# Mixer A: tables loaded in four steps and turned two later in the values' bank, heads ahead of rotation on VectorE, outputs rounded from the bank

## The chip, the cores and the metric

The kernel runs on one core of a Trainium2 chip. The time is that of one execution on the device, in microseconds; a verdict goes by the median of several executions. TensorE (PE in the rows) multiplies, its weight loads are PEld, VectorE is DVE, ScalarE is ACT, SyncE is SP and here only issues DMAs.

## What is computed

Two blocks of layers in fp32 on 256 tokens of width 2048. The change is in the first mixer of the first block, a grouped attention with 16 query heads and 4 key/value heads of 128, in which q and k are normed per head and rotated:

```python
def mixer_a(h, w_qkv, w_o, q_gain, k_gain):
    qkv = h @ w_qkv
    q, k, v = ...                      # 16, 4 and 4 heads of 128
    q = axial_rope(rms_norm(q, q_gain))
    k = axial_rope(rms_norm(k, k_gain))
    logits = einsum('bqkgd,bskd->bkgqs', q_blk, k) * scale
    p = softmax(logits)
    o = einsum('bkgqs,bskd->bqkgd', p, v)
    return o @ w_o
```

## The kernel before

Every fp32 product is made of three products of rounded parts (fp32r): high by high, high by low, low by high. A weight is streamed in units of 1 MB (128 x 2048). For each unit SP issues a load into one of five raw buffers, ScalarE rounds it (`split_high`), VectorE subtracts (`split_low`), and TensorE uses it in one **step**. A load is issued when the step five units earlier has ended, so the issues mark the ends of steps: the load issued first in step s of SP's loop goes out as TensorE ends step s.

Mixer A is the first stage: steps 0 to 23 make k, v and four slabs of q (four units each), steps 24 to 39 the output product. A step's products are 24 of 128x512. Each engine runs a loop over the steps with code in a fixed order, and nothing but semaphores ties the engines together.

Around the products TensorE has other work, at the start of a step:

- **Jobs** (`pe_jobs`, A_JOB_AT): four transposes each of the normed and rotated k or q, in steps 7, 8, 15, 16, 19, 20, 23, 24, 26, 27, in bank 3. Each waits for `rotated`, that is until VectorE's `dve_rotate` has done both halves of the slab. The halves of slab g are at steps 4g+5 and 4g+6; those of the last slab (g = 5) both at step 25.
- **Tables** (`Tables`): small tables of later stages. `load` issues 52 small DMAs into the scratch `y`, `turn` transposes or multiplies them in a bank in six parts, `take` copies each part out on VectorE, `store` writes the bias rows to memory. The attention outputs overwrite that scratch, so head 0's output waits for `stored`.
- **Heads** (`pe_heads`, A_SCORE_AT): head n has its score in step s (steps 16 to 23 one head each, 24 to 27 two each), its transposes (L1263) in s+1, its output product with v (L1273) in s+2. VectorE takes the score's maximum (L1475, L1478), ScalarE the exponential (L1363), VectorE scales it (L1488, L1491), ScalarE copies the transposed probabilities (L1352). The output: VectorE copies it from bank 2 to `out` (L1468), ScalarE rounds it (L1358), VectorE subtracts (L1483).

On VectorE the order of a step is: `dve_take` of a slab (steps divisible by 4), rotation, tables, heads, low split of unit s+2. On ScalarE: job copy, high split of unit s+2, heads, and in steps divisible by 4 the squares and a root for the norm (`act_sizes`), which rotation needs.

Of the kernel before, what the change touches and what calls it, by code (L numbers as in the profile page):

```python
# [21 lines left out]
F32 = mybir.dt.float32  # L22
# [5 lines left out]
P = 128  # L28
# [672 lines left out]
class Tables:  # L701
# [45 lines left out]
        sp.wait_ge(self.c.stored, 16)  # L747

    def turn(self, pe, k):
        c, bank = self.c, self.c.bank[3]  # L750
        if k == 0:
            pe.wait_ge(self.loaded, 16 * len(self.transfers()))
            for i in range(2):
                pe.transpose(bank[:, i * P:i * P + 68], self.small_rows[:, i, :], c.ident[0:68, 0:68])
            ins = pe.transpose(bank[:, 2 * P:2 * P + 2 * CHUNKS], self.bias_rows[:, :], c.ident[0:2 * CHUNKS, 0:2 * CHUNKS])
        elif k < 3:
            pe.wait_ge(self.taken, 2 + 2 * (k - 1))
            for a in range(4):
                ins = pe.transpose(bank[:, a * 2 * FFC:(a + 1) * 2 * FFC], self.conv_rows[:, k - 1, a, :],
                                   c.ident[0:2 * FFC, 0:2 * FFC])  # L760
        else:
            pe.wait_ge(self.filled, 1)
            pe.wait_ge(self.taken, 6 + k - 3)
            g = k - 3
            ins = pe.matmul(bank[0:B_HEADS, :], self.table[:, g * B_HEADS:(g + 1) * B_HEADS], self.hot[:, g, :],
                            start=True, stop=True)
        ins.then_inc(self.turned, 1)
# [2 lines left out]
        dve.memset(self.table[32:33, :], 1.0).then_inc(self.filled, 1)  # L770

    def take(self, dve, k):
        c, bank = self.c, self.c.bank[3]
        dve.wait_ge(self.turned, k + 1)
        if k == 0:
            for i in range(2):
                dve.tensor_copy(c.small[i][:, :], bank[:, i * P:i * P + 68])
            rows = bank[:, 2 * P:2 * P + 2 * CHUNKS].rearrange("p (l k) -> p l k", l=2)
            dve.tensor_scalar(c.bcol[:, :, 0:8], rows[:, :, 0:8], P ** -0.5, None, ALU.mult).then_inc(self.taken, 1)
            dve.tensor_copy(c.bcol[:, :, 8:CHUNKS], rows[:, :, 8:CHUNKS]).then_inc(self.taken, 1)  # L780
        elif k < 3:
            dve.tensor_copy(c.conv[k - 1][:, :, :],
                            bank[:, 0:8 * FFC].rearrange("p (a k) -> p a k", a=4)).then_inc(self.taken, 2)
        else:
            dve.tensor_copy(self.rows[:, k - 3, :], bank[0:B_HEADS, :]).then_inc(self.taken, 1)
# [271 lines left out]
class MixerA:  # L1057
# [4 lines left out]
    def __init__(self, c, consts, scratch, sb):  # L1062
        self.c, self.consts, self.scratch = c, consts, scratch
        self.k, self.v = sb("k", [P, TB, 512]), sb("v", [P, TB, 512])
        self.q = [sb(f"q{i}", [P, TB, 512]) for i in range(2)]
        self.k_t, self.q_t = sb("k_t", [P, A_KV, S]), sb("q_t", [P, 8, S])
        self.tab, self.gains = sb("rope_tab", [P, 2, TB, P]), sb("rope_gain", [P, 2, P])
        self.tab_gain = sb("tab_gain", [P, 2, 2, TB, P])
        self.part, self.squares = sb("part", [P, 4, P]), sb("squares", [P, P])
        self.stat = sb("stat", [P, 2, TB, 5, 4])  # L1070
        self.prob, self.prob_t = sb("prob", [P, 2, TB, S]), sb("prob_t", [P, 2, TB, S])
        self.top, self.neg, self.tot, self.rec = (sb(n, [P, 2, TB]) for n in ("top", "neg", "tot", "rec"))
        self.out = sb("out", [P, 2, S])
        self.gain_rows, self.late_rows = sb("gain_rows", [2 * KT, P]), sb("late_rows", [5 * KT, P])

    def run(self, enter, leave):
# [4 lines left out]
        with st:  # L1081
# [5 lines left out]
                sem(x) for x in ("taken", "summed", "rooted", "rotated", "jobs", "jobs_taken", "own"))  # L1087
            self.scored, self.masked, self.exped, self.weighted, self.turned, self.copied = (
                sem(x) for x in ("scored", "masked", "exped", "weighted", "turned", "copied"))
            self.valued, self.gated, self.rounded, self.lowered = (sem(x) for x in ("valued", "gated", "rounded", "lowered"))  # L1090
            self.tables = Tables(c, self.consts, self.scratch, sem)
            block = st.enter_context(c.nc.Block())

# [44 lines left out]
    def sync(self, sp):  # L1138
# [19 lines left out]
        for s in range(A_STEPS + KT):  # L1158
            load_unit(c, sp, self.u0 + s + RAW)
            if s == 3:  # L1160
                sp.wait_ge(c.x_squared, 8)
            if 3 <= s < 9:
                self.tables.load(sp, s - 3, 6)
            if s == 15:
                self.tables.store(sp)


# [46 lines left out]
    def pe_out(self, pe, j):  # L1214
# [7 lines left out]
        if j == 8:  # L1222
            pe.wait_ge(self.masked, A_HEADS)
            pe.wait_ge(self.copied, A_HEADS)
            pe.wait_ge(self.gated, A_HEADS)
            pe.wait_ge(self.jobs_taken, len(A_JOB_AT))
        pe.wait_ge(c.w_low, u + 1)
        wh, wl = split_view(c, u)
# [7 lines left out]
    def pe_jobs(self, pe, s):  # L1236

        c = self.c
        for i in self.jobs_at(s):
            g, job = self.job(i)  # L1240
            pe.wait_ge(self.rotated, self.rope_index(g) + 1)
            if i:
                pe.wait_ge(self.jobs_taken, i)
            if i == 2:
                pe.wait_ge(self.tables.taken, 9)
            transpose_job(c, pe, job, c.bank[3]).then_inc(self.jobs, 1)
        if 9 <= s < 15:
            if s == 9:
                pe.wait_ge(self.jobs_taken, 2)
            self.tables.turn(pe, s - 9)  # L1250

    def pe_heads(self, pe, s):
        c = self.c
        for i in range(2):
# [11 lines left out]
            for n in self.heads_at(s - 2)[i:i + 1]:  # L1266
# [1 line left out]
                pe.wait_ge(self.copied, n + 1)  # L1268
                pe.wait_ge(self.taken, 4)
                if n:  # L1270
                    pe.wait_ge(self.gated, n)
                for kb in range(TB):
                    ins = pe.matmul(c.bank[2][:, n % 2 * S:(n % 2 + 1) * S], self.v[:, kb, kv * P:(kv + 1) * P],  # L1273
                                    self.prob_t[:, n % 2, kb, :], start=kb == 0, stop=kb == 1)
# [70 lines left out]
    def act_heads(self, act, s):  # L1345
        c = self.c
        for i in range(2):
# [6 lines left out]
            for n in self.heads_at(s - 2)[i:i + 1]:  # L1354
                if n == 0:
                    act.wait_ge(c.stored, 16)
                act.wait_ge(self.gated, n + 1)
                act.activation(c.yh[:, n, :], self.out[:, n % 2, :], ACT.Copy).then_inc(self.rounded, 1)  # L1358
            for n in self.heads_at(s)[i:i + 1]:
                act.wait_ge(self.masked, n + 1)  # L1360
                for qb in range(TB):
# [6 lines left out]
    def vector(self, dve):  # L1368
# [14 lines left out]
        for s in range(A_STEPS + KT):  # L1383
# [16 lines left out]
                self.dve_take(dve, s // 4 - 1)  # L1400
            if s in (31, 32, 36):
                leave.take(dve, {31: 0, 32: 1, 36: 2}[s])
            for g in (0, 2, 3, 4, 5):
                self.dve_rotate(chain, g, s - 4 * (g + 1))
            if 9 <= s < 15:
                self.tables.take(dve, s - 9)
            self.dve_heads(dve, chain, s)
            if 4 <= s < A_STEPS + KT - 1:
                split_low(c, dve, u0 + s + AHEAD)
            if s in (32, 33, 37):  # L1410
# [50 lines left out]
    def dve_heads(self, dve, chain, s):  # L1461
        c = self.c
        for i in range(2):
            for n in self.heads_at(s - 2)[i:i + 1]:
                dve.wait_ge(self.valued, n + 1)
                if n >= 2:
                    dve.wait_ge(self.lowered, n - 1)
                dve.tensor_copy(self.out[:, n % 2, :], c.bank[2][:, n % 2 * S:(n % 2 + 1) * S]).then_inc(self.gated, 1)  # L1468
            for n in self.heads_at(s)[i:i + 1]:
                b = n % 2  # L1470
                if n >= 2:
# [4 lines left out]
                                            ALU.max, accum_out=self.top[:, b, qb:qb + 1])  # L1476
                chain.link(ins)
                dve.tensor_scalar(self.neg[:, b, :], self.top[:, b, :], -1.0, None, ALU.mult).then_inc(self.masked, 1)  # L1478
        for n in self.heads_at(s - 2):
            if n == 0:  # L1480
                dve.wait_ge(c.stored, 16)
            dve.wait_ge(self.rounded, n + 1)
            dve.tensor_tensor(c.yl[:, n, :], self.out[:, n % 2, :], c.yh[:, n, :].bitcast(F32),  # L1483
                              ALU.subtract).then_inc(self.lowered, 1)
        for n in self.heads_at(s):
            b = n % 2
            dve.wait_ge(self.exped, n + 1)
# [1378 lines left out]
```

## Time and profile before

| what | us |
|---|---|
| median of 3 runs | 3349.13 (3347.5 to 3349.84) |
| the profiled execution | 3346.77 |
| its span | 3345.0 |

On the page, TensorE is busy 3287.4 us of the span, VectorE 2021.6, ScalarE 1635.5. In the stretch from 0 to 440 us its idle time in front of Mixer A's work is put down to a DMA of the tables (7.3 us, once), to VectorE's maximum and scaling (5.8 and 4.5), to ScalarE's copy of probabilities (5.1, four times) and to the copy into `out` (0.6). Where an instruction waited, a timeline row ends in the idle time and its releaser.

### The profile page before, as it was taken

To read this page: it belongs to the slowest core of one execution; us is meant where nothing else is said; L and a number is where in the kernel's file an instruction comes from. 1 tells how busy PE (TensorE), PEld (TensorE's weight loads), DVE (VectorE), ACT (ScalarE), POOL (GpSimd) and SP (SyncE) were. 2 spreads that over 40 slices of the span, in tenths; PEclk is the share of its full clock that TensorE was granted. 3 is DMA by queue.
4 is the path that set the end of the run, shared out by engine and by line. 5 is a ranking of instruction groups with operands and counts; after the bars stand their busy time and mean duration, and the time that the engine had idled before them with its cause. 6 is when DMAs were issued, how large, how long until landed. Compare 5 with 4: busy or idle time off the path is not lost. (4 is left out here: it accounts for less than half of the span.)

```text
span 3345.0 us, 43134 instructions
## 1 busy us (share of the span) xinstructions
PE 3287.4 (98%) x18177; PEld 2855.4 (85%) x18177; DVE 2021.6 (60%) x2452; ACT 1635.5 (49%) x1885; POOL 0.2 (0%) x4
## 2 busy tenths in 40 slices
PE   8989999999999999999999999999999999999998
PEld 6768888888888999998888888888898888898987
DVE  5665774675675555555576577466665654664654
ACT  5554553454454444433555355355454653564653
POOL 0000000000000000000000000000000000000000
PEclk9999999999999999999999999999999999999999
DMA  6425556556566555555555555555754456754544
GB/s 220 147 101 176 187 191 214 189 189 215 192 200 202 186 183 177 179 193 176 177 189 189 194 189 190 194 189 189 249 174 142 142 173 220 242 170 137 157 163 177
DMA packets 499242, 615.55 MB, mean 184 GB/s; under 512 B 21781, under 2 KB 383407, under 8 KB 498024
## 3 DMA queue, kind: packets, MB, share of 16 engines
q1 hardware_dynamic: 495464, 606.45, 55.4%
q10 hardware_dynamic: 3584, 6.33, 0.6%
q8 instruction: 144, 2.36, 0.3%
q14 instruction: 50, 0.41, 0.0%
HBM read 606.39 MB, written 12.63 MB: 185 GB/s over the span
## 5 line engine op out<-in xcount | busy, mean ns | idle before, releaser
L243 DVE TENSOR_TENSOR low<-raw,high 128x2048 fp32r<-128x2048 f32 (+3 forms) x563 | 1240.5, 2204 | 852.6 <-ACT high L235 848.2
L235 ACT ACTIVATE high<-raw 128x2048 fp32r<-128x2048 f32 (+3 forms) x563 | 1039.2, 1847 | 1256.0 <-PE bank L281 608.4
L271 PE MATMUL bank<-h,high 128*128 128x512 f32 x4672 | 1124.4, 393 | 3.0 <-PEq L1518 1.0
L271 PEld LDWEIGHTS bank<-h,high 128*128 128x128 f32 x4672 | 859.7, 188 | 178.2 <-issue 9.2
L281 PEld LDWEIGHTS bank<-h,low 128*128 128x128 f32 x4672 | 599.0, 191 | 22.8
L281 PE MATMUL bank<-h,low 128*128 128x256 f32 x4672 | 606.0, 283 | 0.0
L260 PE MATMUL bank<-high,y_high 128*128 128x512 f32 x1208 | 474.0, 392 | 2.3 <-DVE hy_tmp L2577 2.3
L262 PE MATMUL bank<-high,y_low 128*128 128x512 f32 x1208 | 470.8, 390 | 0.0
L261 PE MATMUL bank<-low,y_high 128*128 128x512 f32 x1208 | 470.6, 390 | 0.0
L260 PE MATMUL bank<-high,h 128*128 128x256 f32 (+4 forms) x1112 | 365.2, 328 | 2.3 <-DVE h L521 1.3
L262 PE MATMUL bank<-high,h 128*128 128x256 f32 (+4 forms) x1112 | 355.1, 319 | 0.0
L261 PE MATMUL bank<-low,h 128*128 128x256 f32 (+4 forms) x1112 | 354.4, 319 | 0.0
L260 PEld LDWEIGHTS bank<-high,y_high 128*128 128x128 f32 x1208 | 227.3, 188 | 49.0 <-DVE hy_tmp L2577 2.8
L262 PEld LDWEIGHTS bank<-high,y_low 128*128 128x128 f32 x1208 | 227.0, 188 | 47.7
L261 PEld LDWEIGHTS bank<-low,y_high 128*128 128x128 f32 x1208 | 227.1, 188 | 46.3
L260 PEld LDWEIGHTS bank<-high,h 128*128 128x128 f32 x1112 | 213.6, 192 | 19.4 <-issue 3.5
L261 PEld LDWEIGHTS bank<-low,h 128*128 128x128 f32 x1112 | 213.8, 192 | 13.5
L262 PEld LDWEIGHTS bank<-high,h 128*128 128x128 f32 x1112 | 212.9, 191 | 14.6
L949 DVE SCALAR_TENSOR_TENSOR st_cv<-st_v,conv,st_cv 128x255 f32<-128x255 f32 x352 | 142.8, 479 | 0.0
L877 ACT ACTIVATE st_cv<-st_v,conv 128x256 f32<-128x256 f32 x176 | 91.0, 589 | 4.9 <-DVE st_v L939 4.9
L2406 ACT ACTIVATE hy_tmp<-bank 128x512 f32<-128x512 f32 x34 | 20.3, 598 | 110.9 <-PE bank L281 110.9
L2577 DVE TENSOR_TENSOR hy_tmp<-bank,hy_tmp 128x512 f32<-128x512 f32 x34 | 23.5, 691 | 80.2 <-ACT hy_tmp L2406 80.2
(300 smaller groups left out, 1898.5 us busy)
## 6 DMA issues: line engine op xcount, KB each, us to landing
raw<-in_w_up SPq DMA_DIRECT2D x176, 1024.0 KB, 5.0
raw<-in_w_down SPq DMA_DIRECT2D x88, 1024.0 KB, 5.1
raw<-in_w_in SPq DMA_DIRECT2D x84, 1024.0 KB, 5.2
raw<-in_b_w_qkv SPq DMA_DIRECT2D x72, 1024.0 KB, 5.0
raw<-in_w_out SPq DMA_DIRECT2D x32, 1024.0 KB, 5.0
raw<-in_b_w_o SPq DMA_DIRECT2D x24, 1024.0 KB, 5.1
raw<-in_a_w_qkv SPq DMA_DIRECT2D x23, 1024.0 KB, 5.2
raw<-in_a_w_o SPq DMA_DIRECT2D x16, 1024.0 KB, 5.1
```

The lines of the kernel that those rows point to most:

```text
L235: act.activation(c.high[u % SPLIT][:, 0:n], c.raw[u % RAW][:, 0:n], ACT.Copy).then_inc(c.w_high, 1)
L243: dve.tensor_tensor(c.low[u % RAW][:, 0:n], c.raw[u % RAW][:, 0:n], c.high[u % SPLIT][:, 0:n].bitcast(F32), ALU.subtract).then_inc(c.w_low, 1)
L260: pe.matmul(out, lh, rh, start=start, stop=False, skip_group_check=skip)
L261: pe.matmul(out, lh, rl, start=False, stop=False, skip_group_check=skip)
L262: return pe.matmul(out, ll, rh, start=False, stop=stop, skip_group_check=skip)
L271: pe.matmul(banks[:, i, :], wh[:, k, i * P:(i + 1) * P], c.h[:, k0 + k, :, :].rearrange("p a n -> p (a n)"), start=k0 + k == 0, stop=False ...
L281: ins = pe.matmul(banks[:, i, 0:S], wl[:, k, i * P:(i + 1) * P], c.hh[:, k0 + k, :], start=False, stop=k0 + k == KT - 1, skip_group_check= ...
L877: act.activation(cv[:, par, q, :], v[:, par, q, :], ACT.Identity, bias=taps[:, 3, ch:ch + 1], scale=taps[:, 1, ch:ch + 1]).then_inc(centre ...
L949: ins = dve.scalar_tensor_tensor(out=out, in0=v[:, par, q, src], scalar=taps[:, tap, ch:ch + 1], in1=out, op0=ALU.mult, op1=ALU.add)
L2406: act.activation(self.tmp[:, n % 2, :, :], c.psum[:, bank:bank + 2, S:2 * S], ACT.Copy).then_inc(self.halved, 1)
L2577: dve.tensor_tensor(tmp, c.psum[:, bank:bank + 2, 0:S], tmp, ALU.add).then_inc(self.taken, 2)
```

## The change

1. The tables are loaded in steps 3 to 6 (13 transfers each) instead of 3 to 8 (9 or 8 each).
2. They are turned in steps 11 to 16 instead of 9 to 14, in bank 2 (which holds the heads' outputs from step 18 on) instead of bank 3. The bias store goes out in step 17 instead of 15. The first output product waits for the tables' last part; job 2 no longer does.
3. On VectorE the order of a step is now: `dve_take`, tables, heads, rotation, low split.
4. `out` and its copy are gone. ScalarE rounds an output directly from bank 2, VectorE subtracts from bank 2, ahead of the same step's maximum of the same place in the loop, and an output product waits until the one before has been subtracted (`lowered`), not copied (`gated`).

```diff
@@ Tables.turn, Tables.take
-        c, bank = self.c, self.c.bank[3]
+        c, bank = self.c, self.c.bank[2]
@@ sync
-            if 3 <= s < 9:
-                self.tables.load(sp, s - 3, 6)
-            if s == 15:
+            if 3 <= s < 7:
+                self.tables.load(sp, s - 3, 4)
+            if s == 17:
                 self.tables.store(sp)
@@ pe_jobs
-            if i == 2:
-                pe.wait_ge(self.tables.taken, 9)
             transpose_job(c, pe, job, c.bank[3]).then_inc(self.jobs, 1)
-        if 9 <= s < 15:
-            if s == 9:
-                pe.wait_ge(self.jobs_taken, 2)
-            self.tables.turn(pe, s - 9)
+        if 11 <= s < 17:
+            self.tables.turn(pe, s - 11)
@@ pe_heads
                 if n:
-                    pe.wait_ge(self.gated, n)
+                    pe.wait_ge(self.lowered, n)
+                else:
+                    pe.wait_ge(self.tables.taken, 9)
@@ act_heads
-                act.wait_ge(self.gated, n + 1)
-                act.activation(c.yh[:, n, :], self.out[:, n % 2, :], ACT.Copy).then_inc(self.rounded, 1)
+                act.wait_ge(self.valued, n + 1)
+                act.activation(c.yh[:, n, :], c.bank[2][:, n % 2 * S:(n % 2 + 1) * S], ACT.Copy).then_inc(self.rounded, 1)
@@ vector
+            if 11 <= s < 17:
+                self.tables.take(dve, s - 11)
+            self.dve_heads(dve, chain, s)
             for g in (0, 2, 3, 4, 5):
                 self.dve_rotate(chain, g, s - 4 * (g + 1))
-            if 9 <= s < 15:
-                self.tables.take(dve, s - 9)
-            self.dve_heads(dve, chain, s)
@@ dve_heads
-                dve.wait_ge(self.valued, n + 1)
-                if n >= 2:
-                    dve.wait_ge(self.lowered, n - 1)
-                dve.tensor_copy(self.out[:, n % 2, :], c.bank[2][:, n % 2 * S:(n % 2 + 1) * S]).then_inc(self.gated, 1)
+                if n == 0:
+                    dve.wait_ge(c.stored, 16)
+                dve.wait_ge(self.rounded, n + 1)
+                dve.tensor_tensor(c.yl[:, n, :], c.bank[2][:, n % 2 * S:(n % 2 + 1) * S], c.yh[:, n, :].bitcast(F32),
+                                  ALU.subtract).then_inc(self.lowered, 1)
...
-        for n in self.heads_at(s - 2):
-            if n == 0:
-                dve.wait_ge(c.stored, 16)
-            dve.wait_ge(self.rounded, n + 1)
-            dve.tensor_tensor(c.yl[:, n, :], self.out[:, n % 2, :], c.yh[:, n, :].bitcast(F32),
-                              ALU.subtract).then_inc(self.lowered, 1)
```

VectorE in step 17, before: the rotation of slab 3's first half (`a_q1`, five rows), then head 1 (maximum, `a_neg`, `a_rec`, scaling), then the low split.

```order
L1447 RECIPROCAL a_stat<-a_stat 128x2x4
L1448 TENSOR_TENSOR a_q1<-a_q1,a_stat 128x512
L1450 TENSOR_TENSOR a_part<-a_q1,a_tab_gain 128x8x32 x2
L1454 TENSOR_TENSOR a_q1<-a_q1,a_tab_gain 128x512
L1455 TENSOR_TENSOR a_q1<-a_q1,a_part 128x512
L1475 TENSOR_SCALAR a_prob,a_top<-bank 128x256 x2
L1478 TENSOR_SCALAR a_neg<-a_top 128x2
L1488 RECIPROCAL a_rec<-a_tot 128x2
L1491 TENSOR_SCALAR a_prob<-a_prob,a_rec 128x256 x2
L243 TENSOR_TENSOR low4_53<-raw4,high1 128x2048
```

And now, the same ten rows of VectorE in step 17 (the line numbers are three to eight lower in the changed file):

```order
L1473 TENSOR_SCALAR a_prob,a_top<-bank 128x256 x2
L1476 TENSOR_SCALAR a_neg<-a_top 128x2
L1480 RECIPROCAL a_rec<-a_tot 128x2
L1483 TENSOR_SCALAR a_prob<-a_prob,a_rec 128x256 x2
L1444 RECIPROCAL a_stat<-a_stat 128x2x4
L1445 TENSOR_TENSOR a_q1<-a_q1,a_stat 128x512
L1447 TENSOR_TENSOR a_part<-a_q1,a_tab_gain 128x8x32 x2
L1451 TENSOR_TENSOR a_q1<-a_q1,a_tab_gain 128x512
L1452 TENSOR_TENSOR a_q1<-a_q1,a_part 128x512
L243 TENSOR_TENSOR low4_53<-raw4,high1 128x2048
```

The head's four rows moved ahead of the rotation's five; the low split is still last.

VectorE in step 25, before: the second of the two rotation halves, the copy of an output, the maxima of heads 10 and 11, a subtraction.

```order
L1448 TENSOR_TENSOR a_q1<-a_q1,a_stat 128x512
L1450 TENSOR_TENSOR a_part<-a_q1,a_tab_gain 128x8x32 x2
L1454 TENSOR_TENSOR a_q1<-a_q1,a_tab_gain 128x512
L1455 TENSOR_TENSOR a_q1<-a_q1,a_part 128x512
L1468 COPY a_out<-bank 128x256
L1475 TENSOR_SCALAR a_prob,a_top<-bank 128x256 x2
L1478 TENSOR_SCALAR a_neg<-a_top 128x2
L1475 TENSOR_SCALAR a_prob,a_top<-bank 128x256 x2
L1478 TENSOR_SCALAR a_neg<-a_top 128x2
L1483 TENSOR_TENSOR y_low<-a_out,y_high 128x256
```

And now, from the second maximum on:

```order
L1473 TENSOR_SCALAR a_prob,a_top<-bank 128x256 x2
L1476 TENSOR_SCALAR a_neg<-a_top 128x2
L1480 RECIPROCAL a_rec<-a_tot 128x2
L1483 TENSOR_SCALAR a_prob<-a_prob,a_rec 128x256 x2
L1480 RECIPROCAL a_rec<-a_tot 128x2
L1483 TENSOR_SCALAR a_prob<-a_prob,a_rec 128x256 x2
L1444 RECIPROCAL a_stat<-a_stat 128x2x4
L1445 TENSOR_TENSOR a_q1<-a_q1,a_stat 128x512
L1447 TENSOR_TENSOR a_part<-a_q1,a_tab_gain 128x8x32 x2
L1451 TENSOR_TENSOR a_q1<-a_q1,a_tab_gain 128x512
L1452 TENSOR_TENSOR a_q1<-a_q1,a_part 128x512
L1445 TENSOR_TENSOR a_q1<-a_q1,a_stat 128x512
```

Both heads' maxima and scalings stand ahead of both rotation halves, the last of which ends just before the step's low split.

TensorE in step 29, the last two output products, before:

```order
L1273 MATMUL bank<-a_prob_t,a_v 128x256 [waits st1_gated,st1_taken,st1_copied]
L1273 MATMUL bank<-a_prob_t,a_v 128x256
L1273 MATMUL bank<-a_prob_t,a_v 128x256 [waits st1_gated,st1_taken,st1_copied]
L1273 MATMUL bank<-a_prob_t,a_v 128x256
L260 MATMUL bank<-high,y_high 128x512 [waits w_low]
```

And now:

```order
L1270 MATMUL bank<-a_prob_t,a_v 128x256 [waits st1_lowered,st1_taken,st1_copied]
L1270 MATMUL bank<-a_prob_t,a_v 128x256
L1270 MATMUL bank<-a_prob_t,a_v 128x256 [waits st1_lowered,st1_taken,st1_copied]
L1270 MATMUL bank<-a_prob_t,a_v 128x256
L260 MATMUL bank<-high,y_high 128x512 [waits w_low]
```

The order is the same; the second product waits for the subtraction in the place of the copy.

## Rows read from the trace of the kernel before

**Rows 1.** Page, part 1: TensorE's busy time, share of the span, instructions.

```profile
PE 3287.4 (98%) x18177; PEld 2855.4 (85%) x18177; DVE 2021.6 (60%) x2452; ACT 1635.5 (49%) x1885; POOL 0.2 (0%) x4
```

**Rows 2.** Timeline, PE: start, length, line, operands, [idle before <- releaser].

```profile
73.25 0.46 PE L754 MATMUL bank<-ident,y 68*128 68x68 f32 x2 [7.28 <-DMA y<-in_b_in]
...
134.79 1.12 PE L1263 MATMUL bank<-ident,a_prob 128*128 128x128 f32 x4 [2.95 <-DVE a_prob L1491]
...
189.66 1.10 PE L1281 MATMUL bank<-a_k_t,a_q_t 128*128 128x256 f32 x4 [1.26 <-DVE a_neg L1478]
...
200.39 0.63 PE L1263 MATMUL bank<-ident,a_prob 128*128 128x128 f32 x4 [1.95 <-ACT a_prob_t L1352]
...
205.58 2.04 PE L1281 MATMUL bank<-a_k_t,a_q_t 128*128 128x256 f32 x4 [4.56 <-DVE a_neg L1478]
...
247.92 1.10 PE L1273 MATMUL bank<-a_prob_t,a_v 128*128 128x256 f32 x4 [0.61 <-DVE a_out L1468]
```

**Rows 3.** Timeline of SP's DMA queue, the same columns, steps 9 to 19.

```profile
66.00 0.39 SPq L225 DMA_DIRECT2D raw<-in_a_w_qkv  x1
...
67.55 1.51 SPq L741 DMA_DIRECT2D y<-in_b_in  x5
...
80.81 0.39 SPq L225 DMA_DIRECT2D raw<-in_a_w_qkv  x1
...
86.63 0.39 SPq L225 DMA_DIRECT2D raw<-in_a_w_qkv  x1
...
105.70 0.37 SPq L225 DMA_DIRECT2D raw<-in_a_w_qkv  x1
...
112.33 0.37 SPq L225 DMA_DIRECT2D raw<-in_a_w_qkv  x1
...
118.27 0.37 SPq L225 DMA_DIRECT2D raw<-in_a_w_qkv  x1
...
118.68 0.41 SPq L746 DMA_DIRECT2D bias_rows<-y  x1
...
125.14 0.37 SPq L225 DMA_DIRECT2D raw<-in_a_w_qkv  x1
...
131.88 0.37 SPq L225 DMA_DIRECT2D raw<-in_a_w_qkv  x1
...
144.33 0.37 SPq L225 DMA_DIRECT2D raw<-in_a_w_qkv  x1
...
152.41 0.37 SPq L225 DMA_DIRECT2D raw<-in_a_w_o  x1
```

**Rows 4.** Busy time by stretch; PEclk is the number ahead of the last two.

```profile
135.00:138.50 3.50, 3.50 (x13) 2.99 (x12) 3.43 (x5) 1.28 (x2) 0.00 (x0) 0.55 0.38 146
...
206.00:209.50 3.50, 3.50 (x9) 2.72 (x9) 1.67 (x9) 2.60 (x9) 0.00 (x0) 0.50 0.00 0
```

**Rows 5.** Timeline of DVE, steps 17 to 20.

```profile
128.57 0.20 DVE L1447 RECIPROCAL a_stat<-a_stat 128x8 f32<-128x8 f32 x1 [2.00 <-ACT a_stat L1342]
...
131.78 0.42 DVE L1475 TENSOR_SCALAR_CACHE_REDUCE a_prob<-bank 128x256 f32<-128x256 f32 x1
...
134.65 2.29 DVE L243 TENSOR_TENSOR low<-raw,high 128x2048 fp32r<-128x2048 f32 x1
...
155.11 0.42 DVE L1475 TENSOR_SCALAR_CACHE_REDUCE a_prob<-bank 128x256 f32<-128x256 f32 x1 [0.53 <-PE bank L1281]
```

**Rows 6.** Timeline of ACT, steps 17 and 20.

```profile
132.79 0.51 ACT L1363 ACTIVATE a_prob<-a_prob,a_neg 128x256 f32<-128x256 f32 x1 [0.74 <-DVE a_neg L1478]
...
155.63 0.42 ACT L1358 ACTIVATE y_high<-a_out 128x256 fp32r<-128x256 f32 x1
```

**Rows 7.** Groups by line and form, 0 to 430 us; mean ns after the comma.

```profile
L521 DVE SCALAR_TENSOR_TENSOR h<-bank,gain,h 128x256 fp32r<-128x256 f32 x32 | 13.3, 477 | 8.5 <-ACT h L510 8.5
...
L510 ACT ACTIVATE h<-bank,gain 128x256 fp32r<-128x256 f32 x32 | 12.6, 473 | 10.0 <-PE bank L501 10.0
...
L1483 DVE TENSOR_TENSOR y_low<-a_out,y_high 128x256 fp32r<-128x256 f32 x16 | 6.6, 421 | 0.3 <-ACT y_high L1358 0.2
```

More of the change, by code:

```diff
@@ L772, in take @@
     def take(self, dve, k):
-        c, bank = self.c, self.c.bank[3]
+        c, bank = self.c, self.c.bank[2]
         dve.wait_ge(self.turned, k + 1)
@@ L1072, in __init__ @@
         self.top, self.neg, self.tot, self.rec = (sb(n, [P, 2, TB]) for n in ("top", "neg", "tot", "rec"))
-        self.out = sb("out", [P, 2, S])
         self.gain_rows, self.late_rows = sb("gain_rows", [2 * KT, P]), sb("late_rows", [5 * KT, P])
@@ L1089, in run @@
                 sem(x) for x in ("scored", "masked", "exped", "weighted", "turned", "copied"))
-            self.valued, self.gated, self.rounded, self.lowered = (sem(x) for x in ("valued", "gated", "rounded", "lowered"))
+            self.valued, self.rounded, self.lowered = (sem(x) for x in ("valued", "rounded", "lowered"))
             self.tables = Tables(c, self.consts, self.scratch, sem)
@@ L1224, in pe_out @@
             pe.wait_ge(self.copied, A_HEADS)
-            pe.wait_ge(self.gated, A_HEADS)
+            pe.wait_ge(self.lowered, A_HEADS)
             pe.wait_ge(self.jobs_taken, len(A_JOB_AT))
```

## The prediction

> **What bounds the kernel now.** I read the page first: TensorE is busy 98% of the span [rows 1], so time can be had or lost only where TensorE idles or runs at a lower clock. The change touches only the first stage, Mixer A, steps 3 to 29. There I read, in this order, TensorE's timeline for the gaps [rows 2], the weight issues of the DMA queue, each of which goes out as a step ends and so marks step ends [rows 3], the granted clock around the gaps [rows 4], and then VectorE and ScalarE where TensorE waits for them [rows 5, 6].
>
> The reader is to see one gap of 7.28 us at the start of step 9, for the tables' loads; 2.95 at step 18 for head 1's weighted probabilities; 1.26 at step 24 and 4.56 at step 25 for a head's maximum; 1.95 at step 25 for a copy of ScalarE; 0.61 at step 29 for an output copy [rows 2]. Four more, all under 1.6, are of kinds that the change leaves. After the 2.95 gap the clock is 0.55 and after the 4.56 gap 0.50, that is near 1.2 GHz, for some microseconds in which TensorE works [rows 4]. Those two cost about 1.7 and 2.1 us, half of the time at the low level.
>
> **Tables earlier, turned later.** There are 52 transfers: 13 in each of four steps instead of 9 or 8 in each of six. Five small issues take 1.51 us [rows 3], so 13 take some 4 us and fit a step of 5.4 to 5.8 us with the weight issue. The last goes out in step 6, about 10 us sooner, and the first turn comes two steps later: the wait is gone with over 10 us to spare. Step 9 lasts 66.00 to 80.81 = 14.81 us, step 10, which also turns tables, 80.81 to 86.63 = 5.82 [rows 3]. The six turns still cost their time, two steps later, so the gain is 14.81 - 5.82 = **-9.0 us** (7.28 of idleness, the rest a slow restart). Loads of weights land two steps before use; the denser small ones don't reach TensorE.
>
> The turns with a 33x512 product, in steps 12 to 14 before, are now in 14 to 16. Step 14 lasted 105.70 to 112.33 = 6.63, a step without a turn takes some 5.45, so such a turn costs 1.2 us. The sum of the steps stays, but step 16 is longer by 1.2, and ScalarE, which is behind there with squares and a split, has that much more time before TensorE wants head 1.
>
> **Heads ahead of rotation.** Step 17 before: rotation 128.57 to 131.78 (3.2 us), maximum at 131.78, exponential at 132.79 after 0.74 us of idle ScalarE [rows 5, 6]. Now the maximum comes first, the exponential starts 0.74 sooner, TensorE arrives 1.2 later: the gap of 2.95 falls to 1.0. **-1.9.** Step 25: the two rotation halves stood ahead of the maximum; the gap of 4.56 falls to what is left of the new output path, below, 1.2. **-3.4.**
>
> But VectorE is one queue in order, and a head on it includes the wait for ScalarE's exponential and the scaling. All of this now stands ahead of the rotation, and the rotated q is what the *transposing job* at the start of step 19, 23 and 26 waits for (A_JOB_AT). Take step 18, from the moment TensorE gets head 1's weights (t = 0). VectorE then does the first rotation 3.2, a low split 2.2 (t = 5.4), the output's rest, maximum to exponential 1.0 (131.78 to 132.79), exponential and scaling 1.86 (132.79 to 134.65), second rotation 2.85 (the first less its reciprocal and a link). TensorE needs 7.65 us to the next job: step 19 took 152.41 - 144.33 = 8.08 [rows 3] less its job's 0.43. With the subtraction's 0.4 ahead of the maximum the rotation ends at 5.4 + 0.4 + 1.0 + 1.86 + 2.85 = 11.5, and TensorE waits 11.5 - 7.65 = **+3.85** at step 23. At step 19 the bias store comes on top. It now leaves with step 17. Before, its step's weight issue went at 118.27, the store at 118.68, and SP, which waits for the store, issued again at 125.14: 6.9 us after the step's end [rows 3], since the store queues behind 1 MB of weights. From t = 0 this is 5.9, so rounding starts at 5.9 and not at 5.4, then 0.45 rounding, 0.4 subtraction and the same 5.7 behind it: 12.5 - 7.65 = **+4.9**. At step 26: from the second score of step 25 VectorE needs 1.15 for the product, 1.0, 1.1 and 0.8 for maximum, exponential and scaling, and 6.1 for two rotations, 10.2; TensorE needs 6.3 to the job: **+3.85**. None of these gaps exists in the trace of before, because rotation stood first.
>
> **Outputs rounded from the bank.** VectorE's copy (0.42) goes; ScalarE rounds from the bank; VectorE subtracts from the bank (0.48 by L521's row against 0.42 from SBUF [rows 7]). In its order ScalarE has first a split (1.8) and a copy of probabilities (0.5). VectorE's first subtraction stands ahead of the maximum, which so waits for ScalarE: in step 20 rounding runs at 155.63 to 156.05 where the maximum ran at 155.11 [rows 5, 6]; the maximum moves to 156.5, 1.4 later. In steps with one head it is hidden by the products. In step 24 it is not: 1.26 becomes 2.65, **+1.4**. In steps 26 to 28 the second output product waits for "lowered" instead of "gated", 0.35 each, **+1.1**. In step 29 no copy of probabilities is left, but ScalarE's split of 1.85 is, then 0.45 and 0.5, less 0.87 of the product: 0.61 becomes 2.05, **+1.45**.
> ScalarE reading a bank is bounded by 0.42 (rounding from SBUF [rows 6]) and 0.47 (L510 from the bank [rows 7]); I take 0.42, the same instruction.
> Those two rows say that the bank is no nearer for ScalarE. The Trainium skill (VectorE: DVE Perf Modes, the TRN2 errata) gives ScalarE a fixed 172 cycles from PSUM against 224 from SBUF, at 1.2 GHz an estimate of 0.04 us less per rounding; by it the sum would be some 0.2 us lower.
>
> **Sum without clock.** -9.0 - 1.9 - 3.4 + 4.9 + 3.85 + 3.85 + 1.4 + 1.1 + 1.45 = **+2.25 us**.
>
> **Clock.** Before, 1.7 + 2.1 = 3.8 us behind two gaps. After, three gaps of 3.8 to 4.9 us are longer than the 2.95 one that was followed by the low level, while those up to 1.95 alone weren't. Three at 1.7 is 5.1; I count two and a half, 4.3. Net **+0.5**; bounds: no drop at all -3.8, five drops (steps 24/25 and 29 too) 8.5 - 3.8 = +4.7.
> The Trainium skill (TensorE: Matmul & The Clock Gate, Part 1) has the array at half rate by default after idleness, until activity releases it; by it all three long gaps pay, and the sum would be 0.8 higher.
>
> Profiled execution: 3346.77 (span 3345.0) + 2.7 = 3349.5; the median of the runs shown, 3349.1, lies 2.4 above it, so **3351.8**. 0.2% is 6.7 us, about what a measurement here can tell. The clock's bounds lie 4.3 below and 4.2 above the value taken, and a store that lands 1 us sooner or later moves step 19 by as much: 3346 to 3357 for this case.
>
> **Rivals.**
> *The rotations stay hidden.* If VectorE gets them done before the jobs at 19, 23, 26, the 12.6 us of job gaps are not there and neither are the drops: 2.25 - 12.6 - 3.8 = -14.2, 3335. For it: VectorE is idle in these steps for some microseconds before. Against: that idleness is the wait for ScalarE, which now stands in front. It decides at 3.8 us of slack per rotation. Half-way (only the gap of step 19 and one drop stay) it is 2.25 - 7.7 + 1.7 - 3.8 = -7.5, 3341.6.
> *The clock.* If each of seven gaps (19, 22, 23, 24/25, 26, 28, 29) is followed by a drop of 1.7, it is 11.9 - 3.8 = +8.1 and with 2.25 +10.3: 3359.5, slower. It passes 6.7 us from five drops. Against: none of the gaps under 2 us that stood alone was followed by one.
> *The tables' wait doesn't go*, because the denser loads are slower than SP issues them: +9, 3361. Against: over 10 us of slack.
>
> **How the numbers follow.** Forecast 0.66 (within 0.2% nearly all of it), rotations hidden wholly or half 0.14, clock 0.17, tables 0.03. The predicted time is the forecast's, 3351.8. The range takes the forecast's bounds, the half-way case's neighbourhood and most of the clock's: 3343 to 3359. Faster by over 0.2% 0.12 (a little of the half-way case falls inside), within 0.69, slower 0.19.
>
> **What would show it.** In the new trace: no gap ahead of L754, step 9 at 5.5 us; gaps ahead of the job transposes (L804) of steps 19, 23, 26 of 4 to 5 us with a rotation (the second sum into a_q) as releaser; the gap ahead of the score in step 25 near 1.2, in step 24 near 2.7; a gap near 2 ahead of the last output product. Wrong it would be if L804 never waits, or if the subtraction from the bank waits much longer than ScalarE's 0.5.

## The result, and the profile after

The changed kernel takes 3352.83 us (median of 20 runs, 3351.11 to 3354.36) against 3348.22 (20 runs, 3345.45 to 3350.15) for the kernel before on the same chips: a ratio of 1.0014, 95% interval 1.0007 to 1.002. That is 4.6 us more. It is under the 0.2% (6.7 us) that the prediction took as the limit of what can be told, but the interval does not include 1, so the changed kernel is slightly slower. 3351.8 was forecast.

The page of the changed kernel, TensorE's line and the one of the clock (tenths of full speed in 40 slices of 84 us; the third, 168 to 251 us, is the one with the 8):

```profile
span 3352.1 us, 43103 instructions
PE 3296.8 (98%) x18177; PEld 2862.7 (85%) x18177; DVE 2015.5 (60%) x2436; ACT 1633.9 (49%) x1885; POOL 0.2 (0%) x4
PEclk9989999999999999999999999999999999999999
```

Against [rows 1]: the number of products is the same, and TensorE is busy 9.4 us longer. More busy time for the same products is no idleness: they ran slower. VectorE is busy 6.1 us less: sixteen copies are gone.

TensorE's timeline of the changed kernel, the counterpart of [rows 2] (start, length, line, operands, idle before and its releaser):

```profile
124.30 0.66 PE L1258 MATMUL bank<-ident,a_prob 128*128 128x128 f32 x4 [1.11 <-DVE a_prob L1483]
...
135.76 1.10 PE L804 MATMUL bank<-ident,a_q 128*128 128x128 f32 x4 [3.60 <-DVE a_q L1452]
...
162.70 0.66 PE L1258 MATMUL bank<-ident,a_prob 128*128 128x128 f32 x4 [1.26 <-DVE a_prob L1483]
...
174.15 1.11 PE L804 MATMUL bank<-ident,a_q 128*128 128x128 f32 x4 [3.60 <-DVE a_q L1452]
...
190.48 2.05 PE L1278 MATMUL bank<-a_k_t,a_q_t 128*128 128x256 f32 x4 [2.52 <-DVE a_neg L1476]
...
202.14 0.63 PE L1258 MATMUL bank<-ident,a_prob 128*128 128x128 f32 x4 [1.28 <-ACT a_prob_t L1349]
203.76 1.75 PE L1278 MATMUL bank<-a_k_t,a_q_t 128*128 128x256 f32 x4 [0.99 <-DVE a_neg L1476]
...
214.71 1.12 PE L804 MATMUL bank<-ident,a_q 128*128 128x128 f32 x4 [2.75 <-DVE a_q L1452]
...
251.62 1.81 PE L1270 MATMUL bank<-a_prob_t,a_v 128*128 128x256 f32 x4 [2.02 <-DVE y_low L1465]
```

The 7.28, 2.95 and 4.56 of [rows 2] are gone; three waits of the job transposes (steps 19, 23, 26) are new, each released by a rotation's second sum; steps 24 and 29 wait longer. Two more, 0.90 and 1.33, are as before. All the waits of TensorE in this stage add up to 21.4 us, against 23.3 before. By idleness alone the changed kernel should be 1.9 us faster.

The stage, from the end of step 8 to the end of step 29, by SP's weight issues, as in [rows 3]: 66.00 to 254.52 before, 66.52 to 259.83 after. The rows of before's end and of the changed kernel's start, step 9's end and end:

```profile
254.52 0.37 SPq L225 DMA_DIRECT2D raw<-in_a_w_o  x1
```

```profile
66.52 0.39 SPq L225 DMA_DIRECT2D raw<-in_a_w_qkv  x1
...
71.96 0.37 SPq L225 DMA_DIRECT2D raw<-in_a_w_qkv  x1
...
259.83 0.37 SPq L225 DMA_DIRECT2D raw<-in_a_w_o  x1
```

188.5 us became 193.3: +4.8, which is the whole difference of the medians. (The two profiled spans differ by 7.1; 0.5 lies ahead of the stage, 1.8 behind it, in code that is the same in both.) The 1.8 behind it comes with TensorE's clock. The changed kernel's profile has a stretch at 1.2 GHz there, with TensorE busy for 6.12 us, where the profile of before has the full clock all the way from 2425 to 3336 us. Half of 6.12 is 3.1 us, and the waits of TensorE behind the stage are 0.7 us shorter; that makes 2.3, 0.5 more than the spans show, which stays unexplained. Before, then after (start and end, length, busy time of PE, PEld, DVE, ACT, POOL, then PEclk, the granted clock as a share of full speed, the DMA share and GB/s):

```profile
2425.10:3336.40 911.30, 901.36 (x5168) 782.59 (x5166) 519.14 (x877) 486.43 (x689) 0.00 (x0) 1.00 0.54 172
```

```profile
2856.20:2863.00 6.80, 6.12 (x20) 4.79 (x19) 6.51 (x14) 4.93 (x9) 0.00 (x0) 0.50 0.05 14
```

So two profiles can differ by such a stretch without any difference in the code.

The stretches of TensorE's low clock in the stage, in the same columns. Before:

```profile
69.90:76.70 6.80, 3.45 (x10) 2.82 (x11) 2.76 (x5) 0.00 (x0) 0.00 (x0) 0.50 0.19 67
134.70:138.10 3.40, 3.31 (x10) 2.86 (x11) 3.37 (x5) 1.58 (x2) 0.00 (x0) 0.50 0.48 187
203.00:209.80 6.80, 4.22 (x10) 3.40 (x11) 4.33 (x17) 4.30 (x11) 0.00 (x0) 0.50 0.00 0
```

After:

```profile
135.80:139.20 3.40, 3.40 (x12) 3.06 (x13) 2.11 (x1) 2.30 (x3) 0.00 (x0) 0.50 0.26 100
173.40:180.20 6.80, 6.05 (x19) 5.14 (x20) 3.86 (x6) 3.15 (x4) 0.00 (x0) 0.50 0.26 98
190.40:193.80 3.40, 3.32 (x8) 2.71 (x9) 1.08 (x7) 1.19 (x5) 0.00 (x0) 0.50 0.00 0
204.10:207.50 3.40, 3.40 (x10) 2.65 (x9) 1.63 (x8) 1.96 (x8) 0.00 (x0) 0.50 0.00 0
214.30:217.70 3.40, 2.99 (x11) 2.78 (x12) 2.56 (x2) 1.83 (x2) 0.00 (x0) 0.50 0.64 246
251.90:255.30 3.40, 3.40 (x9) 2.67 (x8) 1.42 (x2) 0.38 (x1) 0.00 (x0) 0.50 0.40 154
```

Only the time in which TensorE works at the low level costs anything, and half of it is the loss, since work at 1.2 GHz takes twice what it takes at 2.4 (the last column of the table of all kernels below bears this out). Before: (3.45 + 3.31 + 4.22) / 2 = 5.5 us. After: 22.56 / 2 = 11.3 us. So the clock took 5.8 us where the waits gave 1.9. The reader should note where the six stretches lie: each begins inside a gap of the timeline above or within 0.4 us of its end, the fourth at a pair of short ones, 1.28 and 0.99.

### The profile page after: what moved, and what is told of

The parts are those of the page before. It is cut to its first block and busy times, and to the rows that moved or that the text cites. A ratio compares the mean times of both kernels' runs of the same rounds, so it can differ in the third digit from the quotient of the medians.

```text
span 3352.1 us, 43103 instructions
## 1 busy us (share of the span) xinstructions
PE 3296.8 (98%) x18177; PEld 2862.7 (85%) x18177; DVE 2015.5 (60%) x2436; ACT 1633.9 (49%) x1885; POOL 0.2 (0%) x4
```

## The experiments

E1, E2 and so on are eight kernels, each timed beside the kernel before on its chip: 3347.84 us for E1 to E4, 3347.76 for E5 to E8. The question was which part of the change gives and which takes, and whether it takes by idleness or by the clock.

**E1, the tables alone.** The kernel before with the change's points 1 and 2 (four load steps, turns at 11 to 16 in bank 2, store at 17). The heads stay behind rotation and `out` stays; the tables' copies on VectorE stand ahead of rotation, as in the change. Part of the edit:

```diff
-            if 3 <= s < 9:
-                self.tables.load(sp, s - 3, 6)
-            if s == 15:
+            if 3 <= s < 7:
+                self.tables.load(sp, s - 3, 4)
+            if s == 17:
...
-        if 9 <= s < 15:
-            if s == 9:
-                pe.wait_ge(self.jobs_taken, 2)
-            self.tables.turn(pe, s - 9)
+        if 11 <= s < 17:
+            self.tables.turn(pe, s - 11)
```

> The kernel before with the tables' part of the change alone (four load steps, turned two steps later in bank 2, store with step 17); rotation still ahead of the heads, outputs still copied to out. My theory (the tables give 9 us, the rest of the change takes it back): 11 to 12 us faster than before, about 3336.5, of which 9.0 are step 9 and the rest the shorter gap at step 18 and its clock drop; no gap ahead of the job transposes L804. Rival (the store that now lands in step 18 costs by itself, or the denser loads collide with weight loads): 3 to 6 us faster only, with a gap in step 18 or 19.

Measured: 3336.17 us, ratio 0.9962 (0.9949 to 0.9974), 11.7 us less. This is as expected. The tables' part is worth more than the 9.0 that the prediction had for step 9, because step 18 gains too, and the rest of the change takes 16.7 us from it.

**E2, the outputs from the bank without the new order.** The changed kernel with rotation put back ahead of the heads; against E1 it differs by the output path alone:

```diff
-            self.dve_heads(dve, chain, s)
             for g in (0, 2, 3, 4, 5):
                 self.dve_rotate(chain, g, s - 4 * (g + 1))
+            self.dve_heads(dve, chain, s)
```

> The changed kernel with rotation put back ahead of the heads on VectorE; tables and rounding from the bank stay. My theory (the order makes the job gaps): no gap ahead of L804, the gap of step 25 back at about 4.4, those of the new output path (steps 24 and 29, 2.5 and 2.0) still there: 6 us faster than before, about 3342. Rival (the job gaps come from the subtraction that waits for ScalarE's rounding): the gaps ahead of L804 stay at 3 or more and the time is within 2 us of the changed kernel.

Measured: 3341.0 us, 0.9975 (0.9964 to 0.9986), 4.8 more than E1. The seven executions lie in two groups, three from 3338.2 to 3338.8 and four from 3341.0 to 3342.1, and the profile is of one of the three; its stage is only 2.8 us longer than E1's. E2's timeline of TensorE has the waits of step 24, 25 and 29, and none at L804:

```profile
178.69 1.10 PE L1278 MATMUL bank<-a_k_t,a_q_t 128*128 128x256 f32 x4 [2.52 <-DVE a_neg L1476]
...
194.60 2.04 PE L1278 MATMUL bank<-a_k_t,a_q_t 128*128 128x256 f32 x4 [4.56 <-DVE a_neg L1476]
...
239.03 1.10 PE L1270 MATMUL bank<-a_prob_t,a_v 128*128 128x256 f32 x4 [2.02 <-DVE y_low L1465]
```

The 2.52 and the 2.02 come with the output path, the 4.56 stays as long as rotation stands ahead of the maximum. Besides, E2's steps 26, 27 and 28 are 0.35, 0.40 and 0.36 us longer than E1's, at the same waits and the full clock: 1.1 in all.

**E3, the new order without the output path.** E1 with the heads ahead of rotation; `out` and its copy stay:

```diff
+            self.dve_heads(dve, chain, s)
             for g in (0, 2, 3, 4, 5):
                 self.dve_rotate(chain, g, s - 4 * (g + 1))
-            self.dve_heads(dve, chain, s)
```

> The tables' part plus heads ahead of rotation, outputs still copied to out. My theory: the gaps ahead of L804 at steps 19, 23 and 26 are there, 3.4 to 4 us each, the score gap of step 25 is gone and those of steps 24 and 29 are at 1.3 and 0.6: 5.5 us faster than before, about 3342.5. Rival (the output path makes the job gaps): no gap ahead of L804 and 14 us faster.

Measured: 3340.89 us, 0.9979 (0.997 to 0.9988), 4.7 more than E1 and 6.9 less than before, where 5.5 was expected. E3's waits of TensorE, 60 to 262 us (total, times, longest):

```profile
PE bank L804 <- DVE a_q L1453: 11.2, 3, 4.0
PE bank L1259 <- ACT a_prob_t L1350: 4.2, 3, 2.0
PE bank L1279 <- DVE a_neg L1476: 1.3, 1, 1.3
```

Three waits of the jobs, 11.2 us, are new. Gone against E1 are 4.56 in step 25, one of 1.56 and one of 0.90, and step 18's is 0.7 shorter. The new order alone makes the L804 waits and alone removes step 25's.

The two parts cost 4.8 and 4.7 us alone and 16.7 together (in the profiled stages 2.8, 5.6 and 15.6). Neither the waits of E2 nor those of E3 explain the 7 us on top.

**E4, the bias store one step sooner.** It asks whether the store, which the prediction had put last at step 19, is last there:

```diff
-            if s == 17:
+            if s == 16:
                 self.tables.store(sp)
```

> The changed kernel with the bias store one step earlier in SP's loop (16 instead of 17). My theory: in the changed kernel the store's landing holds VectorE and ScalarE only in step 18 and costs at most 1.1 us of the first job gap; the first gap ahead of L804 falls from 3.6 to about 2.5 to 3.5, the time by 0 to 1.5 us. Rival (the store is what makes the gap of step 19): the gap falls under 1 and the time by 3 to 5 us.

Measured: 3352.75 us, 1.0012 (1.0003 to 1.0021), nothing against the changed kernel. The gap of step 19 was expected to shrink to between 2.5 and 3.5, and did not. Timelines of ScalarE's first rounding and of the job of step 19, in the changed kernel:

```profile
128.65 0.38 ACT L1355 ACTIVATE y_high<-bank 128x256 fp32r<-128x256 f32 x1 [2.96 <-DMA bias_rows<-y]
```

and in E4:

```profile
125.19 0.38 ACT L1355 ACTIVATE y_high<-bank 128x256 fp32r<-128x256 f32 x1 [0.23 <-PE bank L1270]
...
135.02 1.12 PE L804 MATMUL bank<-ident,a_q 128*128 128x128 f32 x4 [3.61 <-DVE a_q L1452]
```

ScalarE rounds 3.5 us sooner (2.7 when counted from the products of step 18, which E4's profile has 0.7 sooner by itself), and TensorE waits 3.61 as before. VectorE in the changed kernel shows why:

```profile
127.36 2.29 DVE L243 TENSOR_TENSOR low<-raw,high 128x2048 fp32r<-128x2048 f32 x1
129.57 0.42 DVE L1465 TENSOR_TENSOR y_low<-bank,y_high 128x256 fp32r<-128x256 f32 x1
...
135.01 0.69 DVE L1452 TENSOR_TENSOR a_q<-a_q,a_part 128x512 f32<-128x512 f32 x1
```

The rounding had ended at 128.65 + 0.38 = 129.03, before the low split, which ends as the subtraction begins. The store was not last.

**E6 and E7, the two halves of the tables' part.** E6 is the kernel before with the load in four steps and nothing else; E7 is E1 with the load back in six:

```diff
@@ E6, against the kernel before
-            if 3 <= s < 9:
-                self.tables.load(sp, s - 3, 6)
+            if 3 <= s < 7:
+                self.tables.load(sp, s - 3, 4)
@@ E7, against E1
-            if 3 <= s < 7:
-                self.tables.load(sp, s - 3, 4)
+            if 3 <= s < 9:
+                self.tables.load(sp, s - 3, 6)
```

> The kernel before with one edit: the tables loaded in four steps, turned, taken and stored when they were. My theory (the last transfers' landing sets the gap of 7.28 at step 9): the gap is gone, 8 to 9.5 us faster than before, about 3339.5; the gap of 2.95 at step 18 and its clock drop stay. Rival (the denser loads only move the queueing): a gap of 2 us or more ahead of L754 stays.

> The tables' part without the denser loads: loaded in six steps as before, turned two steps later in bank 2, stored with step 17. My theory: the last transfer lands near 73, the first turn comes near 77, so the gap is gone without the four-step load; like the whole tables' part, 11 to 12 us faster than before, 2 to 3 us of it from step 18, where ScalarE has 1.2 us more. Rival (four-step loading is needed): a gap ahead of L754 stays and less than 8 us are gained.

Measured: E6 3337.41 us, 0.9969 (0.9957 to 0.998); E7 3336.48, 0.9965 (0.9952 to 0.9979). E7 came as expected. E6 missed twice: it gained 10.4 us where 8 to 9.5 were expected, and the low clock behind step 18 did not stay. Either half removes the 7.28 us wait by itself; both together (E1) bring no more than E7. E6 keeps the wait of step 18, which the later turns cut to 1.83 in E1 and E7:

```profile
125.36 0.66 PE L1263 MATMUL bank<-ident,a_prob 128*128 128x128 f32 x4 [2.94 <-DVE a_prob L1491]
```

Behind it E6's granted clock is full, where the same gap of the kernel before (2.95 at 134.79) had 0.50:

```profile
125.40:128.80 3.40, 3.40 (x18) 2.98 (x19) 3.37 (x4) 1.33 (x2) 0.00 (x0) 1.00 0.43 167
```

**E8, the gaps filled.** This is the direct test of the clock. In the changed kernel TensorE does 14 idle products of 128x512 (their result is overwritten by the job) where it would stand before the jobs of steps 19, 23 and 26. 42 products are added, TensorE still goes on only when the rotation is done, and the idleness ahead of it goes:

```diff
         for i in self.jobs_at(s):
             g, job = self.job(i)
-            pe.wait_ge(self.rotated, self.rope_index(g) + 1)
             if i:
                 pe.wait_ge(self.jobs_taken, i)
+            if i in (4, 6, 8):
+                for _ in range(14):
+                    pe.matmul(c.bank[3][:, :], c.hh[:, 0, 0:P], c.h[:, 0, :, :].rearrange("p a n -> p (a n)"), start=True, stop=True)
+            pe.wait_ge(self.rotated, self.rope_index(g) + 1)
```

> The changed kernel with 14 idle products (128x512, into the free bank 3, overwritten by the transposes) on TensorE ahead of each of the three job waits of steps 19, 23 and 26: extra work, 3.2 us each, that fits in the gaps. If low clock behind the gaps is a cost of its own, the drops at 135.8, 173.4 and 214.3 are gone and the time falls by 3 to 5 us although TensorE has more to do. Rival (the clock behind the gaps is free, because TensorE waits for VectorE anyway): no change or slower by up to 1 us.

Measured: 3346.68 us, 0.9996 (0.9987 to 1.0005): 6.1 us less than the changed kernel's median, with more work; with each taken against the kernel before beside it (-1.1 and +4.6), 5.7. 3 to 5 were expected. In the two profiles the stage is 4.7 us shorter. E8's timeline at step 19, and its stretches at the low clock:

```profile
130.82 3.33 PE L1244 MATMUL bank<-h 128*128 128x512 f32 x14
134.58 0.66 PE L804 MATMUL bank<-ident,a_q 128*128 128x128 f32 x4 [0.42 <-DVE a_q L1455]
```

```profile
184.60:188.00 3.40, 3.23 (x8) 2.62 (x9) 1.03 (x7) 1.14 (x5) 0.00 (x0) 0.51 0.00 0
198.20:201.60 3.40, 3.40 (x9) 2.66 (x10) 1.44 (x8) 1.81 (x7) 0.00 (x0) 0.50 0.02 5
246.00:249.40 3.40, 3.40 (x10) 2.65 (x9) 1.50 (x2) 0.38 (x1) 0.00 (x0) 0.50 0.39 149
```

The three stretches behind the filled gaps are gone, the other three stay. The four transposes of the job last 0.66 us here and 1.10 in the changed kernel. (3.23 + 3.40 + 3.40) / 2 = 5.0 us of clock instead of 11.3, while waits and fillers together are 1.8 us longer than the changed kernel's waits.

**E5, rotation in the wait.** E1's tables, `out` kept, and in steps 17, 21, 22 and 25 the rotation placed between a head's maximum and its scaling, where VectorE only waits for ScalarE's exponential; elsewhere rotation first. `dve_weights` holds the second loop of `dve_heads`, the scaling:

```diff
+            between = s in (17, 21, 22, 25)
+            if between:
+                self.dve_heads(dve, chain, s)
             for g in (0, 2, 3, 4, 5):
                 self.dve_rotate(chain, g, s - 4 * (g + 1))
-            self.dve_heads(dve, chain, s)
+            if not between:
+                self.dve_heads(dve, chain, s)
+            self.dve_weights(dve, chain, s)
```

> The tables' part; outputs copied to out as before; on VectorE, in steps 17, 21, 22 and 25, the rotation stands between a step's maxima and its scalings (so it runs while ScalarE takes the exponential), in step 18 ahead of the heads as before. My theory (not the place behind the maxima costs, but the wait for the exponential in front of the rotation): the score gap of step 25 is gone, the gaps ahead of L804 are 0 to 2.2 instead of 3.6, 4.03: 15 to 18 us faster than before, about 3331. Rival (any rotation behind the maxima is late): gaps of 3 us or more ahead of L804 in steps 23 and 26, 6 to 10 us faster.

Measured: 3331.57 us, 0.995 (0.9937 to 0.9962): 16.2 us less than the kernel before, as expected, 4.9 less than E7 beside it (E7 lacks the denser load as well, which E1 and E7 show to be worth nothing), and some 21 less than the changed kernel; the fastest of all here. E5's VectorE in step 25:

```profile
189.91 0.17 DVE L1481 TENSOR_SCALAR a_neg<-a_top 128x2 f32<-128x2 f32 x1
189.99 0.42 DVE L1486 TENSOR_TENSOR y_low<-a_out,y_high 128x256 fp32r<-128x256 f32 x1
190.33 0.20 DVE L1450 RECIPROCAL a_stat<-a_stat 128x8 f32<-128x8 f32 x1
...
195.78 0.69 DVE L1458 TENSOR_TENSOR a_q<-a_q,a_part 128x512 f32<-128x512 f32 x1
196.38 0.16 DVE L1493 RECIPROCAL a_rec<-a_tot 128x2 f32<-128x2 f32 x1
196.58 0.62 DVE L1496 TENSOR_SCALAR a_prob<-a_prob,a_rec 128x256 f32<-128x256 f32 x2
```

Rotation runs from 190.33 to 195.78 + 0.69 = 196.47 without a break and VectorE waits for nothing behind it. Of the three L804 waits one is left, in step 26:

```profile
196.52 0.99 PE L804 MATMUL bank<-ident,a_q 128*128 128x128 f32 x4 [2.08 <-DVE a_q L1458]
```

**The sum that ties them together.** For each kernel: the stage as above, all waits of TensorE in it (E8's fillers counted as waits, 10.0 us), half of TensorE's busy time at the low clock, and what is left:

| kernel | stage | waits | clock | rest |
|---|---|---|---|---|
| before | 188.5 | 23.3 | 5.5 | 159.7 |
| E6 load in four | 178.0 | 16.0 | 2.2 | 159.9 |
| E1 tables | 177.7 | 14.9 | 3.1 | 159.7 |
| E7 turns later | 177.5 | 14.9 | 2.9 | 159.7 |
| E3 heads first | 183.3 | 18.4 | 5.2 | 159.7 |
| E5 rotation between | 171.8 | 10.4 | 1.7 | 159.7 |
| E2 outputs from the bank | 180.5 | 18.0 | 1.7 | 160.9 |
| after | 193.3 | 21.4 | 11.3 | 160.6 |
| E4 store sooner | 192.6 | 21.6 | 10.6 | 160.4 |
| E8 gaps filled | 188.6 | 23.2 | 5.0 | 160.4 |

The rest is the same within 0.2 us in the six kernels with the copy into `out`, and 0.7 to 1.2 higher in the four without. Waits and clock account for everything else in these profiles. E2 over E1 is 3.1 of waits, -1.4 of clock, 1.2 of rest; E3 over E1 is 3.5 of waits and 2.1 of clock. The changed kernel over E1 is 6.4 of waits, about what the two parts bring one by one, but 8.2 of clock, where the parts bring 0.7. The 7 us that neither part explained are clock, and E8, which takes stretches away and leaves the order of work alone, gets its gain from the clock too.

## Why the prediction came out as it did

The forecast was +2.7 us and the medians differ by 4.6; the time itself is 1.0 off, since the median of before came out 0.9 lower than in the first three runs. That this is close was partly luck: two halves of the sum were wrong in opposite directions. Without the clock (the restart of step 9 is counted with the clock here) the steps gave +2.9 of waits and +1.1 at steps 26 to 28; measured -1.9 and +0.9. The clock was to give -1.7 for that restart and +0.5 elsewhere, -1.2; measured +5.8. In the forecast's own terms the clock's net is 11.3 - 3.8 = +7.5, beyond its upper bound of +4.7.

- **Tables, -9.0: right** (E6, which has this alone, gained 10.4 with 1.7 of clock behind step 18 in it). No gap stands ahead of the first turn, and step 9 lasts 66.52 to 71.96 = 5.44 us, against 14.81 by [rows 3]. That the denser load would not reach TensorE held. The prediction gave the gain to both edits together; E6 and E7 show that one would do.
- **Step 18, 2.95 to 1.0: right**, 1.11. E6 against E1 shows that the moved table products are 1.1 us of it (2.94 to 1.83), the sooner exponential the other 0.7 (1.83 to 1.11 from E1 to E3).
- **Step 25, 4.56 to 1.2: right**, 0.99. E3 shows the cause, the order of VectorE.
- **Step 23, +3.85: right in kind and nearly in size**, 3.60. VectorE's chain took what was forecast: from the first rotation's start at 162.56 in step 22, as TensorE gets its weights, to the second sum's end at 174.09 is 11.5 us. TensorE needed 8.0 instead of 7.65 until it stood, 162.56 to 170.55.
- **Step 19, +4.9: the term was mis-sized**, 3.60. The step that failed is the landing of the store: the 6.9 us in [rows 3] was taken from SP's next issue, at 125.14. That issue is also the end of step 16, for which SP waits anyway; it bounded the landing from above and did not show it. The store lands by 128.65, 5.4 us after its step's end at 123.22. E4 settles that it doesn't matter: the low split was last, so that step 19 waits as long as step 23.
- **Step 26, +3.85: mis-sized**, 2.75. In E3, where TensorE comes through steps 24 and 25 at full clock, the same wait is 4.03. In the changed kernel it is slower there (190.4 to 193.8, 204.1 to 207.5) and comes later, and the wait shrinks; so does the 1.95 of [rows 2], to 1.28, and one of 0.90 is gone. A slow TensorE hides part of what it waits for. That is why the waits came out below the forecast.
- **Output path: right.** Step 24 2.52 (forecast 2.65), step 29 2.02 (2.05), and the second products' 1.1 is what E2's steps 26 to 28 are longer than E1's. In the steps with one head nothing of it shows. (The forecast's parts of step 29 add up to 1.93, not 2.05, a slip of 0.1.)
- **Clock, +0.5: this failed.** Two and a half stretches of 1.7 us were counted, 4.3 us. There were six, 11.3 us: beside those of the three long gaps, of which step 23's cost 3.0, one behind 2.52 in step 24, one behind the pair of 1.28 and 0.99, and one behind 2.02. The gaps of steps 24 and 29 had been forecast at 2.65 and 2.05, between the longest without a stretch (1.95) and the shortest with one (2.95), and were put at nothing in the sum without a row for it. The rival that counted seven had the mechanism and nearly the size, 11.9 us against 11.3; its 3359.5 was not reached because it took the waits at their forecast size, 4.8 too high; the median of before, 0.9 lower, and the small terms make up the rest. (Its stretches at steps 22 and 28, where the gaps were 1.26 and 1.33, did not come; steps 24 and 25 had one each.) It was given 0.17. What was put against it, that no gap under 2 us that stood alone had been followed by a stretch, still held in the changed kernel, but said nothing of its gaps of 2.0 to 2.8. E8 shows that this is the clock and no by-product of waiting: TensorE is released no sooner after it arrives (waits and fillers are 1.8 us longer), has more work, and the kernel is 5.7 to 6.1 us faster.

Read the other way round: the change removes 12.7 us of waits in steps 9, 18 and 25 and 1.9 in small ones, and puts back 12.6 in steps 19, 23, 24, 26 and 29. The new ones are more and shorter, and each was followed by the low clock.

**What stays open** is when a gap is followed by the low level. Size doesn't tell in these runs. The 3.59 us of step 19 in E3 is followed by it, the equally long one of step 23 is not:

```profile
132.70:139.50 6.80, 5.39 (x17) 4.68 (x18) 3.94 (x4) 3.30 (x4) 0.00 (x0) 0.50 0.36 139
```

```profile
172.20:175.60 3.40, 3.40 (x20) 3.06 (x21) 2.93 (x5) 2.74 (x3) 0.00 (x0) 1.00 0.31 114
```

The 2.02 of step 29 is followed by it in the changed kernel and in E8, not in E2 or E4. The four products behind it last 1.81 us in the changed kernel and 1.10 in E2. The 2.94 of E6 and the 2.95 of before stand at the same place of the same code, 9.4 us apart in time, and only the second is followed by it. So the length of the gap and the code around it don't decide alone; when the gap falls, or what went before it, is a candidate that no run here varied by itself. The Trainium skill (TensorE: Matmul & The Clock Gate, Part 1) has half rate as the default after idleness, released by activity; the prediction read it as a price for each of the three long gaps, and in the changed kernel each paid. The 3.59 of E3's step 23 and the 2.94 of E6 show that a gap of that size need not, so this reading was too simple.

Nor is the number of stretches the same in every execution. Of the changed kernel's 20 executions, the eight from 3351.11 to 3352.18 us have a mean granted clock of 0.994 and the twelve from 3352.56 to 3354.36 one of 0.993; E8's eleven go from 0.997 (3343.4 and 3343.7) over 0.996 (3345.9 to 3346.7) to 0.995 (3348.1 to 3348.9). These groups lie 2 to 3 us apart, so a single profile can stand that far from its kernel's median. The table adds up within each profile, but a difference of 1 to 3 us of clock between two profiles, such as E2's -1.4, can be chance.

## What to carry to other kernels

Where the engine that bounds the kernel is 98% busy, price a new wait twice, once as idleness and once as the stretch at half clock that may follow, and count medium gaps (here 1 to 4 us) as candidates too: here six of them cost 11.3 us of clock beside 21.4 of waiting. Work on a helper engine that somebody waits for belongs in the place where that engine itself waits, not behind the wait: moving rotation behind the heads cost 4.7 us (E3), moving it between maximum and scaling saved 4.9 (E5). And two edits are to be timed together, even when each has been timed alone: here they cost 4.8 and 4.7 alone and 16.7 together, the difference being clock.

## What was unexpected of the hardware

**Filling a gap pays.** Forty-two idle products, 10.0 us of TensorE's time, made the kernel some 6 us faster. In E8 the granted clock is at full speed, that is 2.4 GHz, over the fillers of step 19 and what follows:

```profile
130.80:136.00 5.20, 4.78 (x26) 3.81 (x25) 5.01 (x9) 0.75 (x3) 0.00 (x0) 1.00 0.63 202
```

The changed kernel had 1.2 GHz behind this gap (0.50 from 135.80 to 139.20).

**Reading the bank is not noticeably dearer for these two instructions.** Groups by line and form of the changed kernel, 0 to 430 us:

```profile
L1465 DVE TENSOR_TENSOR y_low<-bank,y_high 128x256 fp32r<-128x256 f32 x16 | 6.8, 423 | 37.7 <-ACT y_high L1355 37.7
...
L1355 ACT ACTIVATE y_high<-bank 128x256 fp32r<-128x256 f32 x16 | 6.0, 378 | 5.6 <-DMA bias_rows<-y 3.0 <-PE bank L1270 2.6
```

and of the kernel before, the rounding from SBUF (the subtraction from SBUF, 421 ns, is in [rows 7]):

```profile
L1358 ACT ACTIVATE y_high<-a_out 128x256 fp32r<-128x256 f32 x16 | 6.6, 413 | 14.2 <-DVE a_out L1468 14.2
```

VectorE subtracts from the bank in 423 ns against 421. The prediction took 0.48 by L521's row; that is another instruction, with one operand more, and was the wrong row to take; it cost the forecast 0.06 us per subtraction. ScalarE rounds from the bank in 378 ns, 35 less than from SBUF. The Trainium skill (VectorE: DVE Perf Modes, the TRN2 errata) has 172 fixed cycles for ScalarE from PSUM against 224 from SBUF, an estimate of 0.04 us less; this trace agrees, and the prediction's "no nearer" was wrong. For VectorE the same table has 120 against 58, an estimate of 0.06 us more from PSUM; the 423 and 421 ns don't show it.

**A store behind a weight.** 48 KB of bias rows, issued 0.4 us behind a transfer of 1 MB on the same queue, released ScalarE 5.0 us after their own issue (123.64 to 128.65). How much of that is the transfer ahead was not separated.
